# Five U buffers and six V buffers in a PEER gather

## The diff under test

One of the seven V buffers becomes a U buffer. Eight small tensors of the sample tokens, which lay in the seventh V buffer before the gathers began, move into the fifth U buffer. The order of the list, the gathers and the arithmetic stay as they are, and so does the memory taken by the eleven buffers.

```diff
@@ -519,8 +519,8 @@
-RU = 4
-RV = 7
+RU = 5
+RV = 6
 V_LAG = 4
@@ -989,15 +989,15 @@
         s_C = flat_v[:, 0:4 * D].rearrange("p (q t n) -> p q t n", q=NS, t=2)
         s_S = flat_v[:, 4 * D:6 * D].rearrange("p (q n) -> p q n", q=NS)
-        s_qd = flat_v[:, 6 * D:6 * D + 3 * NS * NS].rearrange("p (a q t) -> p a q t", a=3, q=NS)
-        s_f = flat_v[:, 6 * D + 200:6 * D + 208]
...
-        s_ey = flat_v[0:NS, 6 * D + 512:7 * D]
-        s_sq = flat_v[0:NS, 6 * D + 512:7 * D].rearrange("p (a n) -> p a n", a=2)
+        s_qd = flat_u[:, 4 * D:4 * D + 3 * NS * NS].rearrange("p (a q t) -> p a q t", a=3, q=NS)
+        s_f = flat_u[:, 4 * D + 200:4 * D + 208]
...
+        s_ey = flat_u[0:NS, 4 * D + 512:5 * D]
+        s_sq = flat_u[0:NS, 4 * D + 512:5 * D].rearrange("p (a n) -> p a n", a=2)
```

More of the change, by code:

```diff
@@ L991, in merged @@
         s_S = flat_v[:, 4 * D:6 * D].rearrange("p (q n) -> p q n", q=NS)
-        s_qd = flat_v[:, 6 * D:6 * D + 3 * NS * NS].rearrange("p (a q t) -> p a q t", a=3, q=NS)
-        s_f = flat_v[:, 6 * D + 200:6 * D + 208]
[L994 to L998, removed]
-        s_ey = flat_v[0:NS, 6 * D + 512:7 * D]
-        s_sq = flat_v[0:NS, 6 * D + 512:7 * D].rearrange("p (a n) -> p a n", a=2)
+        s_qd = flat_u[:, 4 * D:4 * D + 3 * NS * NS].rearrange("p (a q t) -> p a q t", a=3, q=NS)
+        s_f = flat_u[:, 4 * D + 200:4 * D + 208]
+        s_a_all = flat_u[:, 4 * D + 208:4 * D + 240].rearrange("p (h q) -> p h q", h=HEADS)
+        s_den = flat_u[0:NS, 4 * D + 240:4 * D + 244]
+        s_comb = flat_u[0:NS, 4 * D + 244:4 * D + 245]
+        s_stat = flat_u[0:NS, 4 * D + 248:4 * D + 256].rearrange("p (a b) -> p a b", a=4)
+        s_num = flat_u[0:NS, 4 * D + 256:4 * D + 512]
+        s_ey = flat_u[0:NS, 4 * D + 512:5 * D]
+        s_sq = flat_u[0:NS, 4 * D + 512:5 * D].rearrange("p (a n) -> p a n", a=2)
         s_kwm = flat_u[0:NS, 0:2 * D].rearrange("p (a n) -> p a n", a=NS)
```

## What the kernel has to compute

```python
def one(xb):
    ...
    eidx = jnp.take_along_axis(cidx, top_pos, axis=-1)     # 8 heads x 16 experts for each token
    g = jax.nn.softmax(top_v.astype(jnp.float32), axis=-1).astype(xb.dtype)
    u = u_tab[eidx]
    a = jax.nn.gelu(jnp.einsum('td,thkd->thk', xb, u), approximate=False)
    v = v_tab[eidx]
    return jnp.einsum('thk,thkd->td', g * a, v)
```

## Where the time went without the edit

| what | before |
|---|---|
| time, median of 3 | 4389.61 us |
| profiled execution | 4394.07 us, span 4392.3 us |
| busy share PE / DVE / ACT / POOL | 73% / 61% / 17% / 51% |
| mean granted TensorE clock | 0.842 |
| U gathers and V gathers | 1024 each, median 6.6 us from issue to landing |
| U product on DVE (L2186) | 1239.0 us busy; 776.3 us idle for the gathers before it |
| V product on PE (L1676) | 1141.6 us busy; 517.9 us idle for the gathers before it |
| HBM | 1306.07 MB read, 309 GB/s over the span |
| chain that ended last | PE 27%, DMA 24%, POOL 17%, DVE 14% |

### Its profile

The page is one execution under the profiler, slowest core; times in us unless marked ns, Lnnn a source line. Parts: engine busy times, 40 slices in busy tenths (PEclk is TensorE's granted clock), DMA queues, the critical chain, the costliest instruction groups (busy, mean ns, idle before and its releaser), DMA issues.

```text
span 4392.3 us, 37014 instructions
## 1 busy us (share of the span) xinstructions
PE 3215.8 (73%) x11551; PEld 1410.2 (32%) x11551; DVE 2682.8 (61%) x7484; ACT 743.0 (17%) x1493; POOL 2260.5 (51%) x2106
## 2 busy tenths in 40 slices
PE   5699996767878858876587777767667767666676
PEld 4344444434434425433233333333212212100011
DVE  4355652688868642557787667756666665666700
ACT  2122221112323321002233223200000000000000
POOL 2000000444646534664477656657777777777664
PEclk7798887888889879888799888879888878777799
DMA  5254443878899987997999999989999999999997
GB/s 157 76 154 134 140 153 108 300 257 299 307 355 348 343 319 269 368 379 250 328 360 385 325 373 343 379 308 389 392 407 392 387 370 384 396 398 378 345 336 269
DMA packets 518472, 1357.82 MB, mean 309 GB/s; under 512 B 63057, under 2 KB 220297, under 8 KB 515209
## 3 DMA queue, kind: packets, MB, share of 16 engines
q0 software_dynamic: 300256, 1091.74, 66.9%
q1 hardware_dynamic: 218024, 263.77, 17.9%
HBM read 1306.07 MB, written 49.25 MB: 309 GB/s over the span
## 4 chain that ended last, share of the span: by engine, by line
PE 27%; DMA 24%; POOL 17%; DVE 14%; issue 10%; SPq 3%; ACT 1%; DVEq 0%; ACTq 0%; POOLq 0%
DMA c_vb<-in_peer_v,c_idxT 12%; PE c_pj L1562 12%; DMA c_ub<-in_peer_u,c_idx 10%; POOL c_vb L1454 8%; POOL c_ub L1454 8%; PE c_acc L1676 5%; DVE c_ub L2186 4%; SPq L1304 3%; PE c_pW L1520 2%; PE c_pj L1496 2%; DVE c_extra L2219 1%; DMA c_scores<-scores_d 1%; PE c_acc L1621 1%; PE c_pZ L1589 1%; PE c_pY L1581 1%
## 5 line engine op out<-in xcount | busy, mean ns | idle before, releaser
L2186 DVE CUSTOM_DVE_ANT_0 c_ub<-c_ub,c_h 128x1024 f32<-128x1024 f32 x1024 | 1239.0, 1223 | 782.6 <-DMA c_ub<-in_peer_u,c_idx 776.3
L1454 POOL DMA_INDIRECT c_ub<-in_peer_u,c_idx x1024 | 1114.8, 1089 | 813.0 <-DVE c_a L2186 470.3
L1676 PE MATMUL c_acc<-c_vb,c_Z 128*32 128x512 f32 x4096 | 1141.6, 733 | 528.7 <-DMA c_vb<-in_peer_v,c_idxT 517.9
L1454 POOL DMA_INDIRECT c_vb<-in_peer_v,c_idxT x1024 | 1103.7, 1078 | 635.2 <-PE c_acc L1676 372.3
L1562 PE MATMUL c_pj<-weights,c_extra 128*128 128x512 f32 (+1 forms) x2560 | 1080.3, 578 | 96.3 <-issue 49.1
L1562 PEld LDWEIGHTS c_pj<-weights,c_extra 128*128 128x128 f32 x2560 | 504.1, 201 | 644.0 <-issue 605.6
L1676 PEld LDWEIGHTS c_acc<-c_vb,c_Z 128*32 128x32 f32 x4096 | 187.0, 120 | 1355.9 <-DMA c_vb<-in_peer_v,c_idxT 1022.5
L1451 POOL MEMSET c_Z<- 128x1056 f32 x1 | 1.0, 977 | 513.3 <-DVE mixTs L2140 513.3
L1520 PE MATMUL c_pW<-weights,c_extra 128*128 128x256 f32 (+1 forms) x720 | 183.6, 406 | 6.8 <-ACT c_extra L1714 6.8
L1496 PE MATMUL c_pj<-weights,c_extra 128*128 128x512 f32 x256 | 128.1, 655 | 68.1 <-issue 54.6
L1610 PE MATMUL c_pW<-ident,c_extra 128*128 128x128 f32 x64 | 20.5, 419 | 184.5 <-DVE c_extra L2038 184.5
(11 more groups left out here) (322 smaller groups left out, 3398.8 us busy)
## 6 DMA issues: line engine op xcount, KB each, us to landing
weights<-in_w_in SPq DMA_DIRECT2D x88, 1024.0 KB, 20.5
c_extra<-hT_d SPq DMA_DIRECT2D x32, 512.0 KB, 6.8
c_ub<-in_peer_u,c_idx POOLq DMA_INDIRECT x1024, 6.6
c_vb<-in_peer_v,c_idxT POOLq DMA_INDIRECT x1024, 6.6
weights<-in_peer_wq SPq DMA_DIRECT2D x3, 5120.0 KB, 23.0
weights<-in_w_out SPq DMA_DIRECT2D x3, 4096.0 KB, 23.6
weights<-in_w_in SPq DMA_DIRECT2D x22, 512.0 KB
c_extra<-in_peer_wq SPq DMA_DIRECT2D x3, 3072.0 KB, 14.2
```

Of the source, the lines that this page charges most:

```text
L1454: nc.gpsimd.indirect_dma_start(out=out, out_offset=None, in_=io[table], in_offset=bass.IndirectOffsetOnAxis(ap=at, axis=0)).then_inc(loade ...
L1676: last = nc.tensor.matmul(acc[half][j * SUB:(j + 1) * SUB, :], Z[:, lo:lo + SUB], vb[:, turn % RV, half * 512:(half + 1) * 512], start=(s ...
L2186: nc.vector.tensor_tensor_reduce(ub[:, turn % RU, :], ub[:, turn % RU, :], h2[:, b, :], 1.0, 0.0, ALU.mult, ALU.add, a[:, b, k:k + 1]).the ...
```

## A guess before measuring

The prediction took DMA engines as full late in the kernel, with the change acting where GpSimd waits for buffers in use. Terms -25 - 35 + 38 + 32 = +10 us gave 4400 us, 8 times in 10 between 4350 and 4450.

## On the chip

Slower: a run takes 2.3% more time than it did.

| what | before | after |
|---|---|---|
| time, median | 4389.11 us (4 runs, 4377.3 to 4393.08) | 4492.95 us (4 runs, 4462.07 to 4505.41) |
| ratio to before, 95% interval | | 1.0229 [1.0196, 1.0262] |
| profiled execution, span | 4394.07, 4392.3 us | 4505.41, 4503.7 us |

A forecast was written before the change was run, and what follows sets the result against it.

The forecast's parts named there:

- the fifth U buffer gains about 60 us: One more U gather can go while VectorE does other work: -25 us early, -35 us where U and V mix.
- the early stretch where U runs alone: In 800 to 1200 us VectorE is idle for 70 us; a third was estimated to return, -25 us.
- V loses more than U gains: TensorE frees no V row until the group's fourth lands: +38 and +32 us, against -25 and -35 for U.
- V alone: Where V runs alone, one more issue interval, partly absorbed by a shorter queue: 0.8 us in each of 48 groups, +38 us.
- Mixed stretches: Where U and V gathers alternate, V stalls of 2.3 us grow and new ones come: +32 us.
- the DMA engines were full late in the kernel: In 3600 to 4000 us, share 1.01 and 388 GB/s: no division of eleven buffers brings more bytes there.
- strongest way to the other side: VectorE's stalls emptied the DMA queue in mixed stretches; it covers one V buffer fewer: -50, 4340 us; faster had chance 0.33.

## Afterwards

### Why the time came out 104 us longer, and not 10

The main cause is the missing V buffer, through the way in which TensorE frees V rows. It takes them in groups of four and gives back the first buffer only when the fourth row has landed, so with six buffers two V gathers at most are on their way at that moment, and with seven three. The V buffer taken away alone, with four U buffers kept, cost 151 us (4530.78 against 4379.3 us); the U buffer added alone gained 61 us (4318.17 us, in a kernel that leaves out the final gain to make room). With both changes and rows given back two by two, the kernel took 4318.41 us, 0.9874 of the kernel before; with the same order of matmuls but the freeing held back to the fourth row it took 4467.03 us, 1.0203 of it.

- That the fifth U buffer gains about 60 us was right in sum: it gained 61 us by itself. The split was less close: for the early stretch where U runs alone 25 us were set down, and the first tile's 128 gathers gave 17 (336.5 to 319.3 us).
- That V loses more than U gains, since four rows are held, was the right mechanism and the right sign. Its term was mis-sized: 70 us were set down for V and 151 us were measured. This is the step that failed, and it has two parts.
- V alone: 0.8 us in each group, 38 us in all, on the argument that a shorter queue absorbs part of the added interval of 1.24 us between two issues. Between the same gathers the last tile's V rows took 290.2 us instead of 238.5, which is 51.7 / 32 = 1.6 us for each group of four, and the 64 V rows in the middle took 8.8 us more in all (174.5 against 165.7 us by the start times), 0.55 us for each group. Together that is 60 us against the 38. In the last tile TensorE also ran at a lower mean clock, 0.83 instead of 0.96 of its full 2.4 GHz, so part of its matmuls ran at the lower level of 1.2 GHz, after longer waits for rows. The Trainium skill, "TensorE: Matmul & The Clock Gate", section "What's actually happening", says that the throttled clock is the default and that activity releases it; the clock here fell in the stretch where TensorE waited more, which agrees. The waits alone do not set it, though: with matmuls in pairs and the freeing held, the clock there was 0.93. That kernel took 278.8 us, so clock and order together account for about 11 of the 51.7 us. What is left, 40.3 / 32 = 1.26 us in each group, is about the added interval, so I estimate that in the last tile nothing of it was absorbed.
- Mixed stretches: 32 us were set down for V, and about 90 of the 151 us are left for them. Without the mixer, over the list's gathers 1152 to 1920, the step from seven V buffers to six cost 44 us with four U buffers (1114.5 against 1070.3 us) and 71 us with five (1111.5 against 1040.4 us); beside the mixer, over gathers 640 to 1152, it cost 21.5 and 44 us.
- Behind this lies a premise that fell: that the DMA engines were full late in the kernel, by their busy share of 1.01, so that no division of eleven buffers brings more bytes there. Over gathers 1152 to 1920 eleven buffers moved 388 GB/s before, 373 GB/s after, and, divided as after but freed in pairs, 398 GB/s; twelve moved 399 GB/s. The share stayed between 0.98 and 1.01. It says that the engines have work, not that they could not move more. The Trainium skill, "DMA: Bandwidth & Descriptors", section "Specifications", gives 435 GB/s as the fabric's ceiling; the fastest of these stretches stays below it, which agrees.
- A part of the loss does not show as a wait. Over gathers 1152 to 1920 GpSimd was busy for 831.5 us with its 768 issues, 1.08 us each, in the kernel with the change, and for 787.0 us, 1.02 us each, with five U and seven V buffers: 44 of the 71 us between the two are longer issues. With the freeing in pairs it was busy for 794.2 us, and with the same pairs but the freeing held for 832.5 us, so this part goes with the freeing too; what makes an issue longer was not tried.
- The forecast named one strongest way to the other side: that the queue covers most of one V buffer fewer (35 us) while U's stalls cost more (85 us). The runs speak against both sizes, with 151 us for V and 61 us for U.

What stays open: beside the mixer, over gathers 640 to 1152, freeing in pairs brought back only 17 of 44 us. Of the 512.5 us for which GpSimd then still waited for V buffers, 424 us lie between gathers 128 and 1152 by the timeline, where TensorE also has the mixer's matmuls. It probably comes late to its group because of them, as they stand ahead of it in the list; that was argued and not tried.

### What to carry to other kernels

Count a ring of buffers from the release of one to the landing of the transfer that takes its place: buffers that the consumer holds until a whole group is there do not count as prefetch, so one of seven here was one of three. Before buffers are moved between two rings, look at when the consumer frees them; freeing in pairs made six V buffers do the work of seven over the whole kernel (4318.41 and 4318.17 us, both with five U buffers) and cost no memory. And read the room that is left to DMA from the bytes per second of several stretches, not from the busy share.

### What the runs showed of the hardware

With gathers of 128 rows of 4 KB (512 KB), the rate rises with the number on the way, at a DMA share that hardly moves. Over the list's gathers 1152 to 1920, where U and V alternate without the mixer, the medians from issue to landing (us, at the end of a line) were, first before, then after, then with five U and seven V buffers:

```profile
c_ub<-in_peer_u,c_idx POOLq DMA_INDIRECT x384, 6.6
c_vb<-in_peer_v,c_idxT POOLq DMA_INDIRECT x384, 6.5
```

```profile
c_vb<-in_peer_v,c_idxT POOLq DMA_INDIRECT x385, 6.2
c_ub<-in_peer_u,c_idx POOLq DMA_INDIRECT x384, 6.3
```

```profile
c_ub<-in_peer_u,c_idx POOLq DMA_INDIRECT x384, 7.1
c_vb<-in_peer_v,c_idxT POOLq DMA_INDIRECT x384, 6.7
```

With 768 gathers in 1070.3, 1111.5 and 1040.4 us, one went out each 1.39, 1.45 and 1.35 us; by that I estimate 6.55 / 1.39 = 4.7, 6.25 / 1.45 = 4.3 and 6.9 / 1.35 = 5.1 gathers on the way, for 388, 373 and 399 GB/s. These three points go together; they do not tell whether the number on the way or GpSimd's longer issues set the rate. A gather that lands later is here the sign of the faster kernel.
